# Squares of attention's q and k parts and of its outputs moved from ScalarE to GpSimd; the norm's weights put into the permutation and the cosine product

### What is the reference?

```python
def rmsnorm(x, g):
    xf = x.astype(jnp.float32)
    y = xf * lax.rsqrt(jnp.mean(xf * xf, axis=-1, keepdims=True) + EPS)
    return (y * g.astype(jnp.float32)).astype(x.dtype)

# token_mixer
dq = rmsnorm(dq.reshape(B, T, DA_HEADS, 2, DA_HEAD_DIM), p['g_qn'][l])
dk = rmsnorm(dk.reshape(B, T, DA_HEADS, 2, DA_HEAD_DIM), p['g_kn'][l])
...
    q_att = rope_2d(dq)
    keys = jnp.concatenate([rope_2d(dk), k_ctx.astype(dk.dtype)], axis=1)
...
att = diff_attention(q_att, keys, vals, lam)
att = (rmsnorm(att, p['g_sub'][l]) * (1.0 - lam_init)).reshape(B, T, DA_WIDTH).astype(h.dtype)
...
y = jax.nn.sigmoid(gm) * (hm @ p['w_br_m'][l]) + jax.nn.sigmoid(gd) * (att @ p['w_br_d'][l])
out = y @ p['w_out'][l]
```

### Which lines change?

Five edits. ScalarE no longer squares the q and k parts that get rotated; it copies them to SBUF without the norm's weight, and GpSimd squares that copy. GpSimd also does the squares of attention's outputs (SA), at SA's place in its own order. The norm's weights, which ScalarE had multiplied in, are multiplied into two copies of the permutation matrix, once, and into the cosine product. So the squares of the rotated parts start from the bf16 copy instead of the f32 PSUM bank. The two copies of the permutation are made at the start of VectorE's mixer program.

```diff
--- before.py
+++ after.py
@@ -124,6 +124,7 @@
     T.modB = sb("modB", [128, 3, KC, 2])
     T.modG = sb("modG", [128, 3, KC, 2])
     T.perm = sb("a_perm", [128, 128], BF16)
+    T.permg = [T.bada[:, 0:64].bitcast(BF16), T.perm[:]]
     T.blk = sb("a_blk", [128, 128], BF16)
 
     T.arena = sb("arena", [128, 106176 // 4])
@@ -264,7 +265,7 @@
 
 
 
-        "a_in", "a_rp", "a_ck", "a_one", "a_lam", "a_lame", "sqa", "sqp", "sa", "sr", "rs", "qk", "kb", "vb", "sc", "ex", "ao", "od", "ar", "ob",
+        "a_in", "a_rp", "a_ck", "a_pg", "a_one", "a_lam", "a_lame", "sqa", "sqp", "sa", "sr", "rs", "qk", "kb", "vb", "sc", "ex", "ao", "od", "ar", "ob",
 
         "g4", "sgm", "y", "wo", "x2",
 
@@ -764,6 +765,17 @@
                 G.wait_ge(S.x, XTOK.index(("MS", h - 1, part)) + 1)
             x = T.xraw[part == "k0"]
             G.tensor_tensor(T.sq[part], x, x, ALU.mult).then_inc(S.sqp, 1)
+        if kind == "F" and t[1] in ("aq", "ak") and t[3]:
+
+            part, h = t[1][1] + str(t[3]), t[2]
+            G.wait_ge(S.pa, FILL_AT[t[1:]][1])
+            if h:
+                G.wait_ge(S.x, XTOK.index(("MS", h - 1, "q1") if part == "q1" else ("KC", h - 1)) + 1)
+            G.tensor_tensor(T.sq[part], T.xg[part], T.xg[part], ALU.mult).then_inc(S.sqa, 1)
+        if kind == "SA":
+            u, h = t[1:]
+            G.wait_ge(S.od, AOTOK.index(("AO", u, h)) + 1)
+            G.tensor_tensor(T.t[u % 2], T.o[:, u, :], T.o[:, u, :], ALU.mult).then_inc(S.sa, 1)
         if kind == "MS" and t[2] == "k0":
             h = t[1]
             G.wait_ge(S.qk, qk_count(h, "k0"))
@@ -1232,8 +1244,9 @@
             ps = x_bank(k, t).bitcast(F32)
             n = T.xg[part].shape[-1]
             E.wait_ge(S.a_ck, 32)
+            E.wait_ge(S.a_pg, 2)
             E.wait_ge(S.pa, xg_count(h, part))
-            E.matmul(ps[:, 0:n], T.perm[:], T.xg[part], start=True, stop=True).then_inc(S.x, 1)
+            E.matmul(ps[:, 0:n], T.permg[part != "q1"], T.xg[part], start=True, stop=True).then_inc(S.x, 1)
         elif kind == "KC":
 
             h = t[1]
@@ -1501,13 +1514,11 @@
     T, S, A = k.T, k.S, k.nc.scalar
     part, h = u[0][1] + str(u[2]), u[1]
     n = unit_tokens(u)[1]
-    A.wait_ge(S.a_in, 32)
     if h:
 
         A.wait_ge(S.qk, qk_count(h - 1, part))
-        A.wait_ge(S.x, XTOK.index(("MS", h - 1, "q1") if part == "q1" else ("KC", h - 1)) + 1)
-    A.activation(out=T.sq[part], in_=ps[:, 0:n], func=AF.Square).then_inc(S.sqa, 1)
-    A.activation(out=T.xg[part], in_=ps[:, 0:n], func=AF.Copy, scale=T.gat[:, 0:1] if part == "q1" else T.gat[:, 1:2]).then_inc(S.pa, 1)
+        A.wait_ge(S.sqa, sq_count(h - 1, part))
+    A.copy(T.xg[part], ps[:, 0:n]).then_inc(S.pa, 1)
 
 
 def act_gates_log(k, dst, src, n):
@@ -1653,10 +1664,6 @@
                         inst = A.activation(out=T.Es[:, c, kt], in_=ps[:, j * 256:(j + 1) * 256], func=AF.Exp,
                                             scale=T.kcol[h % 2][:, 2 * kt + c:2 * kt + c + 1])
                 inst.then_inc(S.ex, 1)
-        elif kind == "SA":
-            u, h = t[1:]
-            A.wait_ge(S.od, AOTOK.index(("AO", u, h)) + 1)
-            A.activation(out=T.t[u % 2], in_=T.o[:, u, :], func=AF.Square).then_inc(S.sa, 1)
         elif kind == "HA":
             h = t[1]
             A.wait_ge(S.sr, 3 * (h + 1))
@@ -1957,6 +1964,10 @@
     ch.inc(V.tensor_scalar(T.gat[:, 2:3], T.gat[:, 2:3], 1.0 - LAM_INIT, None, ALU.mult))
     ch.wait()
     V.tensor_reduce(T.lsc[:, 0:2], T.lamt[:, 0:4:2, :], AX.X, ALU.add).then_inc(S.a_lam, 1)
+
+    V.wait_ge(S.a_ck, 32)
+    for i in range(2):
+        V.tensor_scalar(T.permg[i], T.perm[:], T.gat[:, i:i + 1], None, ALU.mult).then_inc(S.a_pg, 1)
     for t in ORDER:
         kind = t[0]
         if kind == "F":
@@ -2092,7 +2103,9 @@
             V.wait_ge(S.qk, QKTOK.index(t))
             V.tensor_tensor(T.tb[:, 0:n], T.pst[XTOK.index(t) % 2][:].bitcast(F32)[:, 0:n], T.sin[:, c0:c0 + n], ALU.mult).then_inc(S.xv, 1)
             V.wait_ge(S.pa, xg_count(h, part))
-            ch.inc(V.tensor_tensor(T.ta[:, 0:n], T.xg[part], T.cos[:, c0:c0 + n], ALU.mult))
+            gc = 0 if part == "q1" else 1
+            ch.inc(V.scalar_tensor_tensor(out=T.ta[:, 0:n], in0=T.xg[part], scalar=T.gat[:, gc:gc + 1], in1=T.cos[:, c0:c0 + n],
+                                          op0=ALU.mult, op1=ALU.mult))
             V.wait_ge(S.xv, X_AT[t][1])
             ch.wait()
             if h >= 2:
```

### Where does the old version spend its time?

One profiled execution on the slowest core, in us unless ns is written; L12 is line 12 of the kernel. 1 busy time (PEld: TensorE's weight loads), 2 busy tenths in 40 slices (PEclk: granted clock), 3 DMA queues, 4 the chain that ended last, 5 costly groups with the idle time before them and its releaser, 6 DMA issues.

```text
span 1202.4 us, 19637 instructions; the slowest of 8 cores (1185.6 to 1202.4 us)
## 1 busy us (share of the span) xinstructions
PE 1062.3 (88%) x6830; PEld 588.4 (49%) x6830; DVE 458.5 (38%) x988; ACT 382.8 (32%) x830; POOL 85.9 (7%) x161
## 2 busy tenths in 40 slices
PE   1379989999989998999999678888869999989998
PEld 0134534444434444555666445555534468546655
DVE  0252112322112356824555456666553336312211
ACT  2311111001211125435344466666663132311100
POOL 2000100000100001000001111111001001000000
PEclk9889999999989999989999999999978999989999
DMA  9991895008694502233153280200076507985011
GB/s 191 220 155 26 133 170 100 1 5 136 114 170 79 109 2 52 40 75 89 37 106 80 76 136 15 59 10 28 10 146 111 104 1 134 173 151 104 20 47 59
DMA packets 30449, 104.43 MB, mean 87 GB/s; under 512 B 7892, under 2 KB 17236, under 8 KB 21780
## 3 DMA queue, kind: packets, MB, share of 16 engines
q0 software_dynamic: 15920, 81.60, 40.0%
q1 hardware_dynamic: 14436, 21.59, 5.4%
HBM read 173.22 MB, written 11.55 MB: 154 GB/s over the span
## 4 chain that ended last, share of the span: by engine, by line
PE 71%; DMA 12%; ACT 6%; issue 5%; DVE 4%; POOL 1%; SPq 0%; ACTq 0%; DVEq 0%; POOLq 0%
PE ps L862 14%; PE ps L944 9%; PE ps L1062 7%; PE ps L983 7%; PE ps L1364 7%; DMA wring<-f1w 6%; PE ps L1051 5%; PE ps L1003 5%; DMA arena<-xT 4%; PE ps L1046 4%; PE ps L1300 3%; ACT arena L1653 2%; DMA wring<-f2w 2%; PE ps L1274 2%; PE ps L1378 2%
## 5 line engine op out<-in xcount | busy, mean ns | idle before, releaser
L862 PE MATMUL ps<-hh,wring 128*128 128x512 bf16 x1056 | 237.8, 386 | 19.0 <-DVE hh L1730 10.2
L1763 DVE TENSOR_TENSOR arena<-arena,ps 128x512 bf16<-128x512 f32 (+1 forms) x110 | 69.7, 635 | 296.5 <-PE ps L862 206.6
L862 PEld LDWEIGHTS ps<-hh,wring 128*128 128x128 bf16 x1056 | 103.7, 100 | 151.2 <-issue 35.1
L1451 ACT ACTIVATE arena<-ps 128x512 f32<-128x512 f32 (+1 forms) x110 | 60.9, 554 | 332.9 <-PE ps L862 238.5
L1062 PE MATMUL ps<-hh,wring 128*128 128x512 bf16 (+1 forms) x704 | 136.7, 342 | 7.0 <-DVE arena L1927 2.2
L983 PE MATMUL ps<-hh,wring 128*128 128x512 bf16 (+1 forms) x704 | 117.6, 330 | 6.0 <-DMA wring<-f2w 5.2
L944 PE MATMUL ps<-arena 128*128 128x512 bf16 x528 | 114.8, 379 | 0.0
L1062 PEld LDWEIGHTS ps<-hh,wring 128*128 128x128 bf16 x704 | 65.3, 98 | 64.2 <-issue 16.7
L983 PEld LDWEIGHTS ps<-hh,wring 128*128 128x128 bf16 x704 | 69.2, 99 | 54.0 <-issue 10.3
L944 PEld LDWEIGHTS ps<-arena 128*128 128x128 bf16 x528 | 51.6, 98 | 62.0 <-issue 0.4
L1051 PE MATMUL ps<-wring,hh 128*128 128x256 bf16 x576 | 71.3, 280 | 0.2 <-issue 0.2
(11 more groups left out here) (239 smaller groups left out, 1227.6 us busy)
## 6 DMA issues: line engine op xcount, KB each, us to landing
arena<-w_ada POOLq DMA_DIRECT2D x18, 1024.0 KB, 17.4
wring<-w_ml POOLq DMA_DIRECT2D x14, 1024.0 KB, 8.9
wring<-f1w POOLq DMA_DIRECT2D x8, 1024.0 KB, 41.1
wring<-f2w POOLq DMA_DIRECT2D x8, 1024.0 KB, 14.1
arena<-w_mg POOLq DMA_DIRECT2D x6, 1024.0 KB, 25.1
arena<-f1w POOLq DMA_DIRECT2D x8, 704.0 KB, 20.7
arena<-f2w POOLq DMA_DIRECT2D x4, 1408.0 KB, 26.5
nC<-stage SPq DMA_DIRECT2D x16, 256.0 KB, 2.2
```

The source lines that it names most:

```text
L862: inst = E.matmul(ps[:, 0:n], wv[:, kc, j * 128:(j + 1) * 128], T.hh[:, g, kc, 0:n], start=(kc == 0), stop=(kc == KC - 1))
L1763: V.tensor_tensor(dst, T.sil[idx % 2][:, 0:n], T.ps[2 * (idx % 3) + 1][:, 0:n], ALU.mult).then_inc(S.mul, 1)
```

### What were the times without the change?

| | before |
|---|---|
| median of 3 runs | 1206.03 us |
| the profiled execution: its time | 1203.45 us |
| its span (slowest core) | 1202.4 us |
| granted clock over the span, slowest core | 0.967 |
| busy share: TensorE, VectorE, ScalarE, GpSimd | 88%, 38%, 32%, 7% |
| attention, 690 to 900 us: TensorE, VectorE, ScalarE, GpSimd busy | 174.24, 125.68, 137.33, 28.09 us |

### Did it help?

New time over old: 1.0193, so slower.

The changed kernel took 1227.64 us (median of 4 runs) against 1204.63 us before (median of 4 runs): ratio 1.0193, 95% interval 1.0169 to 1.0217, so 23 us slower. The profiled execution took 1227.31 us. First the page of its slowest core: span, TensorE's busy time, and the shares of the chain of waits by engine and by line.

What follows compares the result with a forecast made beforehand. The prediction took TensorE to be held by late merge-weight loads in GpSimd's in-order program, and to pace what follows. 1206 us before, - 7 (attention) + 23 (late loads) + 2 (lower clock) = 1224 us, range 1211 to 1235 us.

Steps and rivals of the forecast that it cites:

- The loads' start and landing: End of attention: GpSimd's four merge-weight loads start at 911.9 us instead of 877.5 us and land from 922 to about 939 us.
- The price of the lateness, 23 + 2 us: First merge group: fourth product waits for the fourth load, 23 us lost; TensorE's likely lower clock adds 1 to 3 us.
- What follows moves along: After the first merge group: the rest is paced by TensorE and moves along with the delay.
- Attention gives back 7 us, a third of the freed time: Attention: some 20 us of squares leave ScalarE; about 7 us returns, from work ahead of exponentials that TensorE waits for.
- VectorE's fused product costs next to nothing: Attention: VectorE's fused product was claimed to add next to nothing; no time was given.
- The way to end not slower: All ScalarE-released idle in attention (24 us) goes, loads land as fast as before: about 1205 us; faster 0.03, within 0.5% 0.05.

### Why was the prediction right, and where its terms were off?

Forecast were 1224 us and a loss; measured were 1227.64 us and a loss of 1.93%. The main cause is the one that was named: GpSimd works in order, and in the changed kernel the last head's output squares stand ahead of its four loads of the merge weights. The last of these squares waits for the end of attention, and only behind it the loads are issued. They go out at 909.6 us instead of 877.5 us, and TensorE waits for each of them, 22.7 us in all. With the same squares on GpSimd and only the loads put ahead of them the kernel took 1196.82 us, 0.47% less than the one before; with the loads held back and no square moved it took 1231.05 us. So the late loads cost 28.9 us, and the moved squares by themselves gave 5.7 us back. The forecast was 3.6 us low: its price was 3.9 us too small and its gain 1.3 us too large, and the kernel before, now with a fourth run, is 1.4 us faster than the 1206 us it started from. The Trainium skill says in PSUM — Partial Sum Buffer, section "Engine vs sequencer instructions", that GpSimd's queue is strictly first in, first out; the trace agrees: the loads go out at 909.63 us, as the last square of 0.61 us, begun at 909.07 us, ends.

Point by point:

- **The loads' start and landing.** Said was a start at 911.9 us, right behind the combination of the last head's outputs, and the fourth load there at about 939 us; the slowest core had 909.6 and 939.1 us. The order of events is as said. That the times agree so closely is in part luck: the forecast counted no gain of attention in them, on this core the combination began only 2.4 us earlier than before (908.32 against 910.75 us), and the slowest load took 27.8 us where 25.5 us had been counted. On cores 0, 2 and 5, which are nearly as long, the loads started at 904.0 to 904.6 us and the fourth was there at 934.3 to 934.6 us.
- **The price of the lateness, 23 + 2 us.** Too small: 28.9 us, by the two kernels that differ only in the place of the loads. From the start of that combination to the fourth product of the first merge group it took 5.4 us before and 32.8 us after, 27.5 us more instead of 23 us. Two things were missing. The loads were slower: the fourth was there 30.8 us behind the start of the combination, not 28.3 us. And the last head's six transposes and VectorE's copy of them, which the fourth product needs, stand in TensorE's program behind the wait for the fourth load: it is there at 939.1 us, the product begins at 941.16 us, 2.1 us later. The slowest load took 27.8 to 29.8 us in the four kernels in which GpSimd issued the next six merge loads before these four had landed, and 23.8 to 25.8 us in the four in which it didn't; that the ones slow the others was not tested. The lower clock cost 2.7 us behind the last wait (3.57 and 2.92 us for two products that took 1.89 us each), within the 1 to 3 us that were said.
- **What follows moves along.** Right: from the fourth product to the end it is 285.1 us after and 286.3 us before, and 284.8 to 288.6 us in the six variants.
- **Attention gives back 7 us, a third of the freed time.** Near: 5.7 us (0.47% of 1203.4 us; by the interval 3.6 to 7.6 us). But it doesn't come from both parts. The q and k squares alone gave 6.9 us, the outputs' squares alone cost 2.3 us, each with the loads in time; TensorE's idle time ahead of the score products was 16.6 us with the first and 22.8 us with the second. The q and k squares stood in ScalarE's program directly ahead of exponentials that TensorE waited for (24.7 us of idle time before); the copy that stays there is shorter too without the weight, 592 ns against 696 ns. The outputs' squares take 0.42 us on ScalarE and 0.61 us and more on GpSimd, and VectorE, also in order, stands at their sums meanwhile: 16.0 us of waits instead of 4.1 us. That this wait is what costs the 2 us is argued, not shown. A lower clock in some heads took part of the gain back, 3.9 us of TensorE's time on the slowest core of the changed kernel (three groups of 16 matmuls at 2.92, 3.22 and 3.47 us instead of 1.91 us).
- **"VectorE's fused product costs next to nothing".** True of its 512-column form (753 ns against 700 ns), not of the 256-column one (593 ns against 419 ns, 8 times). Of the latter, one at 797.72 us took 0.79 us beside a GpSimd square that began at 797.62 us, and one at 770.29 us, with GpSimd idle, 0.47 us. With the outputs' squares alone on GpSimd even the unfused product took 548 ns. And another operation of VectorE paid: the products at the end of the outputs' norm went from 420 to 620 ns. In one head of the changed kernel, GpSimd's square runs right across them (VectorE's three products, GpSimd's square, and TensorE's transposes that wait 1.15 us for the products, before 0.73 us):

```profile
789.46 1.93 DVE L2154 TENSOR_TENSOR arena<-arena 128x256 bf16<-128x256 f32 x3
...
789.88 1.23 POOL L774 TENSOR_TENSOR nm_sqb<-nm_sqb 128x512 bf16<-128x512 bf16 x1 [2.26 <-ACT nm_sqb L1521]
...
791.54 0.49 PE L1327 MATMUL pst<-idb,arena 128*128 128x128 bf16 x6 [1.15 <-DVE arena L2154]
```

Three products took 1.93 us instead of 1.09 us, and the square 1.23 us instead of 1.04 us. At the end of the last head (911.20 us), with no square beside them, the same three took 1.09 us in the changed kernel too. The Trainium skill, in SBUF — State Buffer, section "Who interferes with whom", says that a VectorE instruction with two SBUF inputs contends with a GpSimd instruction that reads SBUF. The trace agrees: these products have two such inputs, and with the outputs' squares alone on GpSimd, without the q and k squares there, they stayed at 419 ns.
- **The way to end not slower,** all of the 24 us of ScalarE's waits returned, didn't come: 15.9 us of them were left, and TensorE's wait ahead of the transposes grew from 5.5 to 8.6 us.

### What carries over to other kernels?

Before moving work onto an idle engine that also issues transfers, look in its program for what stands behind the new work: an operation that waits for the end of a stage holds back every load behind it that the next stage needs. Put the loads ahead of the first operation that waits that long, and verify in the timeline that they go out when they should: with the loads behind just one GpSimd square too many, the kernel took 1209.58 us instead of 1196.82 us, 12 us by the ratios. And freed time is worth only what stood ahead of an awaited result: the q and k squares had taken ScalarE 11.1 us in the stretch looked at and gave 6.9 us, the outputs' squares had taken it 8.8 us and gave nothing.

### What did the runs show of the hardware that was not expected?

With ScalarE relieved, attention's heads were no longer alike. On core 5 of the kernel before, the transposes of successive heads are 28.9, 27.3, 27.3, 27.3 and 25.8 us apart; on core 5 of the changed kernel 26.4, 28.0, 26.4, 28.0 and 24.6 us. In the long ones the granted clock falls for some microseconds. Two rows of TensorE on that core, the same group of 16 matmuls in a short and in a long head, and the stretches around the second:

```profile
744.47 1.91 PE L1063 MATMUL ps<-wring,hh 128*128 128x256 bf16 x16
...
770.85 3.52 PE L1063 MATMUL ps<-wring,hh 128*128 128x256 bf16 x16
```

```profile
768.00:771.00 3.00, 1.80 (x18) 0.75 (x15) 2.55 (x9) 2.39 (x7) 0.02 (x1) 0.96 0.12 42
...
771.00:774.00 3.00, 3.00 (x15) 2.11 (x14) 2.83 (x6) 0.65 (x2) 1.63 (x2) 0.50 0.26 90
```

In the stretch from 771 us the clock is 0.50 (the 1.2 GHz level); in the stretch before, TensorE had been busy for 1.80 of 3 us, with several short waits. In the other long head the group took 3.46 us. In the kernel before it took 1.91 us in each of these heads. So a head with shorter waits and the full clock is 0.9 us shorter than before, and the lower clock then costs 1.6 us, the difference of the two rows and of the two kinds of head: such a head ends up 0.7 us longer than before. On the slowest core (7) this group took 2.92, 3.22 and 3.47 us in three heads in a row, 3.9 us more together than at the full clock; in the kernel before, the group is slow in the first head only (3.21 us on its slowest core). So the clock took back part of what the shorter waits gave. The kernel with the q and k part alone shows such heads too (28.0 and 27.9 us on core 5). Why some heads and not others was not tested and stays open.
